# TensorE multiplies the identity by itself in three pauses of a two-block transformer kernel

### What does this kernel compute?

```python
# first block
h = h + rms_norm(mixed, g_mix_post)                  # mixed = heads @ w_out
fn = rms_norm(h, g_ffn_pre)
ff = (silu(fn @ w_ffn_gate) * (fn @ w_ffn_up)) @ w_ffn_down
...
gate = sigmoid(rms_norm(h, g_ple_pre) @ w_ple_gate)
h = h + rms_norm(gate * (p @ w_ple_proj), g_ple_post)
# second block
h = layer_norm(x) * (1 + sc1) + sh1
proj = h @ w_in                                      # latents, q, k, v
...
x = layer_norm(ALPHA * x + g1 * (heads @ w_o), ln1_g, ln1_b)
h = layer_norm(x) * (1 + sc2) + sh2
q = h @ w_pq                                         # queries of the expert lookup
...
```

### Which lines change?

Ahead of three waits TensorE multiplies the 128 x 128 identity (float32) by itself, 80, 105 and 160 times. The products go to the first 128 columns of PSUM bank 4, 5 or 7, where nothing reads them; the transposes behind the wait overwrite them.

```diff
+WARM_H3, WARM_N5, WARM_H2 = 80, 105, 160
...
         @block.tensor
         def _(pe):
+            def keep_running(n, b):
+                for _ in range(n):
+                    pe.matmul(bank[b][:, 0:P], ident[:, :], ident[:, :], start=True, stop=True)
+
...
                 wout_chunk(n, (1,)).then_inc(multiplied, 1)
 
+            keep_running(WARM_H3, 4)
             pe.wait_ge(sem("h3_normed"), 2 * T)
...
                 pgate_chunk(j, (1,)).then_inc(multiplied, 1)
 
+            keep_running(WARM_N5, 5)
             pe.wait_ge(sem("hn_ready"), 3)
             pe.wait_ge(sem("mod_ready"), ADA_U)
...
                 wo_b_chunk(b, (1,)).then_inc(multiplied, 1)
 
+            keep_running(WARM_H2, 7)
             pe.wait_ge(sem("h2_ready"), 3)
```

### What did one profiled run look like?

The page is one execution under the profiler, slowest core; times in us unless marked ns, Lnnn a source line. Parts: engine busy times, 40 slices in busy tenths (PEclk is TensorE's granted clock), DMA queues, the critical chain, the costliest instruction groups (busy, mean ns, idle before and its releaser), DMA issues.

```text
span 3323.4 us, 44695 instructions
## 1 busy us (share of the span) xinstructions
PE 3154.6 (95%) x16970; PEld 2698.8 (81%) x16970; DVE 2194.3 (66%) x2539; ACT 1476.3 (44%) x1477; POOL 801.2 (24%) x534
## 2 busy tenths in 40 slices
PE   8999899999999997999968999999999799999996
PEld 6988688888877776878758988888888688888885
DVE  6666787887788876456677586666654555555556
ACT  4556534344334455345533435545554343344342
POOL 1100000000000000000015887878787111011010
PEclk9999999999999998999989999999999899999998
DMA  7445577777779864774423658788766666666663
GB/s 253 170 172 185 227 262 271 280 273 279 284 277 324 285 247 154 263 258 144 151 97 140 214 160 282 253 256 256 225 215 188 220 247 241 237 244 241 240 241 125
DMA packets 195012, 754.37 MB, mean 227 GB/s; under 512 B 53794, under 2 KB 53826, under 8 KB 124242
## 3 DMA queue, kind: packets, MB, share of 16 engines
q1 hardware_dynamic: 129700, 664.86, 56.2%
q0 software_dynamic: 55984, 71.19, 7.7%
q10 hardware_dynamic: 9216, 16.78, 1.3%
HBM read 714.82 MB, written 37.93 MB: 226 GB/s over the span
## 4 chain that ended last, share of the span: by engine, by line
PE 42%; POOL 17%; issue 5%; DVE 4%; DMA 4%; ACT 1%; POOLq 0%; SPq 0%; DVEq 0%; ACTq 0%
POOL weight_dram L2863 16%; PE bank L423 13%; PE bank L425 13%; PE bank L424 13%; DMA weight_dram<-misc 1%; DMA ring<-in_down 1%; DVE misc L2083 1%; DMA ring<-in_wo_pq 1%; PE bank L509 0%; DMA ring<-in_stream 0%; DMA ring<-in_rows 0%; PE bank L1094 0%; PE bank L1242 0%; PE bank L879 0%; PE bank L1092 0%
## 5 line engine op out<-in xcount | busy, mean ns | idle before, releaser
L429 PE MATMUL bank<-h_both,ffn_hi 128*128 128x512 f32 x3072 | 1076.4, 396 | 10.1 <-DVE part_lo L2617 8.0
L2617 DVE TENSOR_TENSOR part_lo<-ring,ffn_hi 128x2048 fp32r<-128x2048 f32 x248 | 568.0, 2292 | 367.4 <-ACT ffn_hi L1815 366.8
L1815 ACT ACTIVATE ffn_hi<-ring 128x2048 fp32r<-128x2048 f32 x252 | 482.8, 1916 | 566.2 <-PE bank L425 303.4
L429 PEld LDWEIGHTS bank<-h_both,ffn_hi 128*128 128x128 f32 x3072 | 578.3, 188 | 157.7 <-issue 12.1
L2863 POOL DMA_INDIRECT weight_dram<-misc x256 | 566.9, 2215 | 110.8 <-issue 104.5
L430 PE MATMUL bank<-h_both,part_lo 128*128 128x256 f32 x1664 | 463.2, 278 | 0.0
L423 PE MATMUL bank<-ffn_hi,coef_hi 128*128 128x512 f32 x1024 | 399.7, 390 | 18.5 <-DVE part_lo L2617 17.4
L425 PE MATMUL bank<-ffn_hi,coef_lo 128*128 128x512 f32 x1024 | 399.3, 390 | 0.0
L424 PE MATMUL bank<-part_lo,coef_hi 128*128 128x512 f32 x1024 | 399.3, 390 | 0.0
L430 PE MATMUL bank<-h_both,raw_lo 128*128 128x256 f32 x1408 | 391.9, 278 | 0.0
L1365 ACT ACTIVATE ffn_hi<-ring 128x2048 fp32r<-128x2048 f32 x133 | 254.2, 1915 | 308.2 <-DMA ring<-in_stream 107.5
(11 more groups left out here) (402 smaller groups left out, 5685.7 us busy)
## 6 DMA issues: line engine op xcount, KB each, us to landing
ring<-in_u_table SPq DMA_DIRECT2D x128, 1024.0 KB, 4.9
ring<-in_v_table SPq DMA_DIRECT2D x128, 1024.0 KB, 4.8
misc<-in_w_ada SPq DMA_DIRECT2D x192, 512.0 KB, 5.6
ring<-in_gateup SPq DMA_DIRECT2D x88, 1024.0 KB, 4.8
ring<-in_first SPq DMA_DIRECT2D x56, 1024.0 KB, 4.8
ring<-in_down SPq DMA_DIRECT2D x44, 1024.0 KB, 7.5
ring<-in_stream SPq DMA_DIRECT2D x40, 1024.0 KB, 5.0
ring<-in_wo_pq SPq DMA_DIRECT2D x32, 1024.0 KB, 4.8
```

The lines of the kernel that those rows point to most:

```text
L429: nc.tensor.matmul(out[:, 0:2 * S], hi, x_pair, start=start, stop=False)
L1815: a.activation(part_hi[j % PARTS], raw[j % RAW], ACT.Copy).then_inc(sem("hi_ready"), 1)
L2617: v.tensor_tensor(part_lo[j % PARTS], raw[j % RAW], part_hi[j % PARTS].bitcast(F32), ALU.subtract).then_inc(sem("lo_ready"), 1)
```

### How long did it take before?

| | us |
|---|---|
| median of 3 runs | 3316.48 |
| lowest, highest | 3313.46, 3319.2 |
| the profiled execution, its own time | 3324.95 |
| its span in the profile | 3323.4 |

### What happened to the run time?

Slower: a run takes 0.76% more time than it did.

| | before | after |
|---|---|---|
| median, us | 3317.78 (4 runs) | 3341.56 (4 runs) |
| lowest, highest | 3313.46, 3319.2 | 3337.82, 3345.34 |
| the profiled execution, its own time | 3324.95 | 3337.82 |
| its span | 3323.4 | 3336.2 |
| TensorE matmul busy, us | 3154.6 | 3216.6 |

The ratio is 1.0076, with a 95% interval of 1.0061 to 1.0091: the changed kernel takes 23.8 us longer by the medians (20 to 30 by the interval). Sizes of the whole change are therefore taken from medians, and the traces are used for single stretches.

A forecast was written before the change was run, and what follows sets the result against it. TensorE was taken to bound the kernel around all three places, with its pauses on the path. Overrun 28.1 us, less 8 for the clock and 4 for delay taken up, gave 16 us longer: 3332 us, range 3321 to 3341.

The forecast's parts named there:

- 28.1 us of overrun: At all three pauses, fillers of 17.2, 22.6 and 34.4 us overrun by 6.3, 8.4 and 13.4 us, all on the path.
- 8 for the clock: After the three pauses, 19.6 us of work at 1.2 GHz takes 9.8 at 2.4 GHz; 8 us counted as saved.
- 4 for delay taken up further on: Soon after gate/up and latent products start, a short VectorE wait swallows delay and weights get prepared meanwhile: 3 to 5 us.
- The fillers don't shorten the pauses: Ahead of gate/up, latent products and queries, fillers only fill TensorE's waits of 10.9, 14.2 and 21.0 us.
- A plain float32 product of 128 columns costs 0.215 us: Filler price, from four 512-column float32 products of one panel taking 3.44 us, 0.86 each.
- The filler might cost only what a transpose does: At all three pauses, 0.109 us each, ending inside every pause with the warm clock kept: 3308 us; no separate chance given.
- short waits behind the start of gate/up and of the latent products: A short wait for VectorE there would swallow some of the delay, part of the 3 to 5 us more.

### Why the direction was right and the size wrong

The main cause of the measured outcome is the overrun: 80, 105 and 160 plain float32 products of the identity take 17.9, 23.5 and 35.7 us, while the pauses of TensorE that they are put into last 10.9, 14.2 and 21.0 us. The rows that TensorE waits for are ready 7.0, 9.3 and 14.7 us before it looks, and each of these delays lies on the path that sets the end. With the fillers cut to 47, 62 and 92 products, which end inside the pauses, the kernel took 3314.0 us, 27.6 less than with the full ones. With the full counts as transposes, half as long each, it took 3315.1. With the counts doubled it took 3423.6, 82 us more (74 to 88) for 77 us of added products.

The forecast was a sum: 28.1 us of overrun, less 8 for the clock, less 4 for delay taken up further on, 16.1 us in all. Measured were 23.8. Of the 7.7 us between them 2.9 lie in the overrun and 4.8 in the savings. Step by step:

- *The fillers don't shorten the pauses, and TensorE must end them before it looks at its wait.* Right. In the trace after, no idle time is left before the transposes.
- *A plain float32 product of 128 columns costs 0.215 us, by the 512-column ones, so the overrun is 28.1 us.* Right in kind, 2.9 us too small in size: it is 0.223 us, and the overrun 31.0. The product shows as two records, and 128 columns are slightly dearer than a quarter of 512. The page FP8 and Floating Point Precision of the Trainium skill (TensorE Precision Notes) has true float32 as four passes through the array; in this trace a rounded product of 512 columns takes 0.227 us from start to start. If that is one pass, four passes of 128 columns take the same 0.227 us, an estimate, and the 0.223 us measured agrees.
- *The clock stays up and saves 8 us; delays that are taken up further on save 3 to 5 more.* This step failed: 12 us of savings were forecast, and overrun less measured loss leaves 31.0 - 23.8 = 7.2 us (1 to 11 by the interval). The clock did stay up: 1.00 behind all three pauses, where it was 0.50. But the fillers that fit the pauses, which keep this clock and have no overrun, made the kernel only 2.7 us faster (from 5.6 faster to 0.7 slower).
- *The filler might cost only what a transpose does and end in the pauses, for 3308 us.* It cost twice that. Fillers that do cost so little were tried, and gave 3315.1 us (3311.7 to 3318.0 by the interval): they end 2.1, 2.7 and 3.6 us ahead of the rows, and the clock behind the pauses was 0.60, 0.53 and 0.50, so the full clock that the 3308 us counted on wasn't there.

Where the clock's gain goes is read from the transposes behind each pause, of which the last waits for the evictions of the ones before. In the kernel before (the line lists shortest, median and longest duration, first and last start):

```profile
L903 PE MATMUL bank<-ident,nat x32: 272/273/476, 397.9 to 407.3; 128*128 128x128 f32 x32
...
L1006 PE MATMUL bank<-ident,nat x32: 270/272/476, 1286.0 to 1312.6; 128*128 128x128 f32 x32
...
L1229 PE MATMUL bank<-ident,nat x32: 272/415/473, 1707.9 to 1719.8; 128*128 128x128 f32 x32
```

The same instructions in the kernel with fillers that fit:

```profile
L909 PE MATMUL bank<-ident,nat x32: 272/273/329, 397.9 to 405.9; 128*128 128x128 f32 x32
...
L1013 PE MATMUL bank<-ident,nat x32: 270/272/421, 1282.7 to 1306.7; 128*128 128x128 f32 x32
...
L1237 PE MATMUL bank<-ident,nat x32: 272/273/329, 1704.4 to 1715.1; 128*128 128x128 f32 x32
```

The stretches go from 9.4, 26.6 and 11.9 us to 8.0, 24.0 and 10.7: 5.2 us in all, not the 9.8 that half the slow stretches would be. Half of the missing 4.6 us is added waiting: in the windows behind the pauses, 19.6 us long together, TensorE is idle for 1.3 us in the kernel before and for 3.6 us with fillers that fit, since it waits for the transposed blocks to be taken out of PSUM. The other half isn't traced to a wait. The third stretch shows the waiting for VectorE in the changed kernel and in the kernel before, in this order (us in total, times, longest):

```profile
PE bank L1237 <- DVE h_both L638: 2.1, 5, 1.3
```

```profile
PE bank L1229 <- DVE h_both L637: 0.6, 1, 0.6
```

A second gain came 13 to 15 us behind the start of the first transposes, where TensorE waits 2.1 us for VectorE's low parts, in all traces alike. In the kernel before, the clock behind this wait is 0.54; in the changed kernel and in the one with fitting fillers it is 1.00. In the kernel with doubled fillers it is 0.60 all the same, although its clock had been 1.00 since the pause. The windows of the kernel before, of the changed kernel and of the doubled one:

```profile
412.30:416.00 3.70, 3.63 (x11) 3.11 (x12) 3.60 (x5) 3.35 (x4) 0.00 (x0) 0.54 0.74 297
```

```profile
417.70:421.40 3.70, 3.70 (x21) 3.23 (x22) 3.60 (x4) 3.35 (x4) 0.00 (x0) 1.00 0.71 288
```

```profile
435.60:439.30 3.70, 3.70 (x13) 3.16 (x14) 3.60 (x4) 3.35 (x4) 0.00 (x0) 0.60 0.72 290
```

Behind a wait of 1.6 us after the third pause it is the kernel with fitting fillers that has a slow clock, where the kernel before and the changed kernel have 1.00. Its window:

```profile
1720.00:1723.50 3.50, 3.31 (x15) 3.31 (x16) 3.50 (x3) 0.03 (x1) 0.00 (x0) 0.51 0.73 286
```

How much was saved on the way is read from the starts of the transposes behind the third pause. With fitting fillers they start 3.4 us earlier than in the kernel before (1704.4 against 1707.9). In the changed kernel they start 21.5 us later, where its fillers overran by 31.0: 9.5 us saved. In the doubled kernel they start 101.1 us later for 108.0 us of overrun: 6.9 saved. Behind the pauses themselves the changed kernel gains no more than the fitting one (8.0, 23.9 and 10.6 us from first to last transpose); the difference arose between the pauses. With fitting fillers the clock was 0.51 for 7 us from 911 us on, 0.57 for 4 us from 1201 us on, behind a wait of 1.8 us, and 0.50 for 17 us from 1341 us on; at the same instructions of the changed kernel it was 0.76, 1.00 (with the same wait) and 0.60. Each of these is one execution, so how much of it is chance stays open, and no run isolates it. By the medians the savings are 7.2 us in the changed kernel and 2.7 with fitting fillers, and the intervals are wide enough to make them the same number.

Late in the kernel a second thing differs between executions. GpSimd scatters the weights of the chosen experts to memory with 256 indirect DMAs, which make up 16% of the chain that ended last, and TensorE waits for the result (17.4 us before, 13.7 in the changed kernel). Their lines in the kernel before, the changed kernel and the doubled one:

```profile
L2863 POOL DMA_INDIRECT weight_dram<-misc x256: 1541/1553/3620, 1876.2 to 2583.4; - x128
```

```profile
L2871 POOL DMA_INDIRECT weight_dram<-misc x256: 1541/1555/3654, 1896.7 to 2598.2; - x128
```

```profile
L2871 POOL DMA_INDIRECT weight_dram<-misc x256: 1541/1553/3556, 1977.0 to 2685.1; - x128
```

From first to last start they take 707.2, 701.5 and 708.1 us, 706.3 with fitting fillers and 703.3 with transposes: an order that doesn't follow the fillers. The changed kernel's first scatter starts 20.5 us after that of the kernel before, its last only 14.8 us after. So 5.7 of the 11.0 us by which the difference of the two spans (12.8) falls short of that of the medians (23.8) lie here.

The forecast also counted on TensorE's short waits behind the start of gate/up and of the latent products swallowing some of the delay. They didn't. The first is 2.05 us before and 2.08 us after: VectorE makes these low parts behind the transposed blocks in its program, and they start at 410.0 us before and at 415.4 us after. The second is 2.3 us before, 1.9 in the changed kernel, and 2.0 with fitting fillers, which delay nothing.

### What carries over to other kernels?

Filler that holds an engine's clock up has to end before the wait it stands ahead of; price it by start-to-start times of the same type and shape in the trace (here 0.223 us for a plain float32 product of 128 columns, against 0.11 for a transpose), because each microsecond beyond the pause is one of the whole time. Before putting it in, ask what a faster engine would wait for next: a slow stretch of 19.6 us promised 9.8 us, 5.2 were gained there, and 2.7 of the whole time (from 5.6 down to nothing). Filler that kept the clock behind the pauses and filler that ended 2 to 4 us early and didn't keep it gave nearly the same time, 3314.0 and 3315.1 us, so no gain from the kept clock is shown here.

### What was unexpected of the hardware?

Transposes alone kept the granted clock at 1.00 for 17.1 us. The page TensorE: Matmul & The Clock Gate of the Trainium skill (part 4, PE-mode transpose) says that the full clock doesn't engage in transpose mode; here it didn't fall in it either, and the measurement decides for a clock that is already up. Whether transposes alone would raise it from 0.50 no run here shows.

A wait of 2.1 us can be followed by the slow clock or not. Behind the first pause it was followed by 1.00 in the changed kernel and by 0.60 in the one with doubled fillers, with the same wait and a clock of 1.00 ahead of it in both.
